# Putting normalised rows away in DRAM to lend their room to input weights, in a fused transformer-layer kernel

## The chip, the cores and the metric

One core of a Trainium2 chip runs the whole program. The time is the device time of one execution in microseconds (us). Before the change three runs gave 558.96, 558.40 and 556.82 us, a median of 558.4. The engines are named as the profile names them: PE (TensorE), DVE (VectorE), ACT (ScalarE), POOL (GpSimd) and SP (SyncE, which here only issues transfers).

## The reference

One layer of a diffusion backbone on 640 tokens of width 1024 (512 sample tokens and 128 prompt tokens): modulation, one input projection, windowed attention beside a gated short convolution, an output projection, a first LayerNorm, a mixture of 16 experts and a second LayerNorm. What the change touches is the part from the first LayerNorm on, cut here to one token group:

```python
xs = _layer_norm(ALPHA * xs + ga * mix, ln1_g[l], ln1_b[l])
xs = _layer_norm(ALPHA * xs + gf * _hier_moe(xs * (1 + cf) + sf, *moe_params),
                 ln2_g[l], ln2_b[l])

# in _hier_moe: each token goes to 2 of 16 experts
hid = jnp.einsum("nd,edf->nef", t, w_exp_in)        # w_exp_in  (16, 1024, 512)
a, up = jnp.split(hid, 2, axis=-1)
act = jax.nn.silu(a) * up * gate[:, :, None]
return jnp.einsum("nef,efd->nd", act, w_exp_out)    # w_exp_out (16, 256, 1024)
```

The output of the first LayerNorm (`xs` after line one, `x1` in the kernel) is needed twice: at once, for the router and the experts, and again at the very end as the residual. In between, the expert loop runs. All weights are float32: an expert has 2 MiB of input weights and 1 MiB of output weights.

## The kernel before

The program is written by hand for each engine, with semaphores between them; what stands in an engine's list is what it does, in that order.

**Precision.** Each float32 operand is split into a high part (an ACT copy to a rounded type, `w_hi`) and a rest (a DVE subtraction, `w_lo`), and each product is made of three matmuls (`three`, lines 1802 to 1804).

**First LayerNorm.** The five tiles of 128 tokens are worked in the order `T_ORDER` (prompt tile 4, then sample tiles 0 to 3). ACT writes the normalised rows back into `x1`, a view of the 20 KB per partition `g1` tile, and counts `s_xn`, one a tile. The gain and shift of that LayerNorm are not applied to `x1` yet; the modulated rows for the experts go to DRAM as `h2_dram` (in the trace `h_rows`).

**Expert loop.** Sixteen experts, one after the other, each on a capacity of 128 rows. For each expert POOL gathers its rows from `h2_dram` by index (L691, counted in `s_hg`), PE transposes them (`turn_rows`, L2205, eight matmuls an expert), ACT and DVE split them, PE multiplies by the input weights (`up_half`), ACT and DVE make silu times up, PE transposes and multiplies by the output weights (`down`), ACT copies the result (L1037) and POOL scatters it to DRAM (L698). Beside that ACT copies and DVE subtracts the weights of coming experts: L1003 and L1477 for half an expert's input weights, L1013 and L1549 for its output weights.

**Where input weights wait.** A half load is 1 MiB (128 partitions of 8 KB). Experts 0 and 1 have places of their own. From expert 2 on, halves go round a set of half homes: four in `raw`, and from expert 4 on a fifth in `uni`. Function `half_home` says which home, which semaphore and which count; `expert_in` (SP, L544) waits until the home's last user has been subtracted (`s_wlo` for first halves, `s_wlp` for second halves) and issues the load. Output weights (`expert_out`, SP, L568) have two homes, and the load for expert e waits until the rest of expert e - 2 is made (`s_olo`). All of these loads go through one hardware queue, SP's; the gathers and scatters go through POOL's.

**Order on SP.** SP's list is in program order, and an instruction that waits holds all behind it. In the loop: both halves of expert e, then the output weights of expert e - 2. One wait in the early part, `s_hg[1]`, holds SP until expert 1's rows have been gathered, since the output weights of expert 1 share a stretch of `uni` with what stood there before.

**Final stage.** When the last experts' weights have been used, SP loads the modulation rows (L596), ln2_g (L599), ln1_g and ln1_b (L601, L602) and ln2_b (L603). DVE multiplies each `x1` tile by ln1_g (L1774), adds ln1_b and sums each row (L1778); PE adds alpha times these rows to PSUM (`residual`, L2297). Once all scattered expert rows are in DRAM, SP loads them by token (L615), ACT and DVE weight them (L1126, L1734), and DVE goes through the closing pass (L1741, L1753) tile by tile; the outputs are stored.

Of the kernel before, what the change touches and what calls it, by code (L numbers as in the profile page):

```python
# [5 lines left out]
def build(nc, ins, outs):  # L6
# [11 lines left out]
    NS = ins["x_sample"].shape[1]  # L18
    NP = ins["x_prompt"].shape[1]
    D = ins["x_sample"].shape[2]  # L20
    TOK = NS + NP
    P = 128
# [12 lines left out]
    NE = ins["w_expert_in"].shape[1]  # L35
# [3 lines left out]
    CH = 512  # L39
# [33 lines left out]
    with ctx:  # L73
# [3 lines left out]
        def sem(name):  # L77
            return ctx.enter_context(nc.semaphore(name))
# [8 lines left out]
        raw = sb("raw", [P, 2, KD * CH])  # L87
        g1 = sb("g1", [P, NT * D])
        uni = sb("uni", [P, UNI])
# [25 lines left out]
        def dram(name, shape, dt=fp32):  # L115
            return nc.dram_tensor(name, shape, dt, kind="Internal").ap()

        def dap(t, offset, pattern):
            return bass.AP(tensor=t.tensor, offset=offset, ap=pattern)
# [3 lines left out]
        bias_dram = dram("bias_windows", (HEADS * CB, 3 * TW))  # L123
        mod_dram = dram("mod_rows", (4 * KD * 2, P))
        h2_dram = dram("h2_rows", (TOK, D))
        y_dram = dram("expert_rows", (2 * PAGE, D))


# [3 lines left out]
        x1 = x_nat  # L132
# [31 lines left out]
        ln1_b = uni[:, 4 * D:5 * D]  # L164
        ln_t = [uni[:, 6224:6224 + D], uni[:, 9520:9520 + D]]
        h2_held = [strips(v) for v in (uni[:, D:2 * D], uni[:, 3 * D:4 * D], uni[:, 2 * D:3 * D], uni[:, 4 * D:5 * D],
                                       uni[:, 5200:5200 + D])]
        fifth = uni[:, 9520:9520 + 4 * CH]
        h2_T = uni[:, 10544:10544 + D].rearrange("p (k t) -> p k t", k=KD)
        rt = uni[:, 9520:10240]  # L170
        group_logits = uni[:, 7760:7760 + P]
# [4 lines left out]
        x1_shift = uni[:, 10240:10240 + D]  # L176
# [60 lines left out]
        SLOT, NTH, LAST, LOADS = {}, {}, {}, [[], []]  # L237
        for c in STREAM:
            b = 1 if c == ("w", NW - 1) or c[0] == "a" else 0
# [3 lines left out]

        SUM0 = [0, 4, 8, 12, 12 + NT, 16 + NT, 20 + NT]

        E0 = 2 * NW
        LAST_HI_AT = [1, 2, 3, 4]
        CONV_HI_AT = [5, 7, 8, 9]
# [56 lines left out]
        s_mhi = sem("mix_hi_ready")  # L305
        s_mlo = sem("mix_lo_ready")
        s_vec = [sem("ln1_vectors_loaded_sample"), sem("ln1_vectors_loaded_prompt")]
        s_xr = [sem("x_reloaded_sample"), sem("x_reloaded_prompt")]
        s_wrl = sem("router_weights_and_biases_loaded")
        s_mo = sem("mix_out_ready")  # L310
        s_mor = sem("mix_out_read")
# [2 lines left out]
        s_xn = sem("normed_ready")  # L314
# [4 lines left out]
        s_zero = sem("zeros_ready")  # L319
        s_g0h = sem("first_rows_hi_half_ready")  # L320
        s_g0l = sem("first_rows_lo_half_ready")
        s_x1b = sem("x1_shift_loaded")
        s_o0 = sem("first_expert_one_hot_ready")
        s_h2t = sem("h2_transposed")
        s_h2c = sem("h2_T_ready")
# [44 lines left out]
        s_aid = sem("alpha_identity_ready")  # L370
        s_x1 = sem("x1_ready")
        s_xg = sem("x1_times_gain")
        s_x1g = sem("x1_gain_loaded")
        s_sq = sem("squares_summed")
        s_fz = sem("final_rows_with_residual")
        s_fu = sem("final_rows_times_gain")
# [19 lines left out]

        def half_home(e, h):

            if e < 4:
                return raw[:, e % 2, 4 * h * CH:4 * (h + 1) * CH], s_raw[e % 2][h], 16 * (len(LOADS[e % 2]) + 1)  # L400
            i = 2 * (e - 4) + h
            if i % 5 == 0:
                return fifth, s_small, 64 + 16 * (i // 5 + 1)
            b, hh = divmod(i % 5 - 1, 2)
            return raw[:, b, 4 * hh * CH:4 * (hh + 1) * CH], s_raw[b][hh], 16 * (len(LOADS[b]) + i // 5 + 2)

        def w_slot(t, i):
            return t[:, i % 2, :].rearrange("p (k n) -> p k n", k=KD)
# [40 lines left out]
        def _(sp):  # L449
# [76 lines left out]

            def expert_in(e, h):
                home, landed, _ = half_home(e, h)
                i = 2 * (e - 4) + h
                if e == 3:  # L530

                    sp.wait_ge(s_h2, 1 if h == 0 else H2)
                elif i == 0:

                    sp.wait_ge(s_lp, NT)
                    sp.wait_ge(s_xn, NT)
                elif i > 0:
                    before_e, before_h = (2 + (i - 1) // 2, (i - 1) % 2) if i < 5 else (4 + (i - 5) // 2, (i - 5) % 2)
                    if before_h == 0:
                        sp.wait_ge(s_wlo, before_e + E0 + 1)  # L540
                    else:
                        sp.wait_ge(s_wlp, before_e + 1)
                src = we_in[e].rearrange("(p k) n -> p k n", p=P)
                sp.dma_start(home.rearrange("p (k n) -> p k n", k=4), src[:, 4 * h:4 * h + 4, :]).then_inc(landed, 16)  # L544

            def first_in(e, h):

                if e == 0:
                    sp.wait_ge(s_mo0, 1)
                else:  # L550
                    sp.wait_ge(s_mo, NT)
                src = we_in[e].rearrange("(k p) n -> p k n" if e == 0 else "(p k) n -> p k n", p=P)
                sp.dma_start(w_place[:, e, :].rearrange("p (k n) -> p k n", k=KD)[:, 4 * h:4 * h + 4, :],
                             src[:, 4 * h:4 * h + 4, :]).then_inc((s_raw3, s_x)[e][h], 16)

            def expert_out(e):
                slot = e % 2
                if e < 2:

                    sp.wait_ge(s_h2, H2)  # L560
                    sp.wait_ge(s_h2t, NT)
                    sp.wait_ge(s_h2s[2 * e], 16)
                    if e == 1:
                        sp.wait_ge(s_h2s[1], 16)
                        sp.wait_ge(s_hgt, 1)
                else:
                    sp.wait_ge(s_olo, e - 1)
                sp.dma_start(raw_o[:, slot, :].rearrange("p (k n) -> p k n", k=2),  # L568
                             we_out[e].rearrange("(p k) n -> p k n", p=P)).then_inc(s_rawo[slot], 16)
# [6 lines left out]
            for e in range(2):  # L576
                for h in range(2):
                    first_in(e, h)
            expert_out(0)
            expert_in(3, 1)  # L580
            expert_in(4, 0)
            sp.wait_ge(s_hg[1], 16)
            expert_out(1)
            expert_out(2)
            expert_in(4, 1)
            for e in range(5, NE + 2):

                if e < NE:
                    expert_in(e, 0)
                    expert_in(e, 1)  # L590
                expert_out(e - 2)

            sp.wait_ge(s_wlo, E0 + NE - 1)
            sp.wait_ge(s_wlp, NE - 1)
            for j in range(2):
                sp.dma_start(fin_v[:, j, :].rearrange("p (s c) -> p s c", s=KD),  # L596
                             dap(mod_dram, (3 * KD * 2 + j) * P, [[0, P], [2 * P, KD], [1, P]])).then_inc(s_fv, 16)
            sp.wait_ge(s_wlo, E0 + NE)
            sp.dma_start(fin_v[:, 2, :], dap(ins["ln2_g"], 0, [[0, P], [1, D]])).then_inc(s_fv, 16)  # L599
            sp.wait_ge(s_hgt, NE - 1)  # L600
            sp.dma_start(x1_gain, dap(ins["ln1_g"], 0, [[0, P], [1, D]])).then_inc(s_x1g, 16)  # L601
            sp.dma_start(x1_shift, dap(ins["ln1_b"], 0, [[0, P], [1, D]])).then_inc(s_x1b, 16)  # L602
            sp.dma_start(fin_v[:, 3, :], dap(ins["ln2_b"], 0, [[0, P], [1, D]])).then_inc(s_fv, 16)  # L603
            sp.wait_ge(s_olo, NE)
            sp.wait_ge(s_slot, 1)
# [565 lines left out]
        def _(dve):  # L1171
# [596 lines left out]
                                           op1=ALU.add).then_inc(s_finl, 1)  # L1768

            V.tensor_scalar(alpha_id, ident, ALPHA, None, ALU.mult).then_inc(s_aid, 1)  # L1770
            dve.wait_ge(s_x1g, 16)
            dve.wait_ge(s_xn, NT)
            for t in T_ORDER:
                V.tensor_tensor(x1[:, t, :], x1[:, t, :], x1_gain, ALU.mult).then_inc(s_xg, 1)  # L1774
            dve.wait_ge(s_x1b, 16)
            dve.wait_ge(s_xg, NT)
            for n, t in enumerate(T_ORDER):
                V.tensor_tensor_reduce(out=x1[:, t, :], in0=x1[:, t, :], in1=x1_shift, scale=1.0, scalar=0.0, op0=ALU.add,  # L1778
# [587 lines left out]
```

## Time and profile before

| what | value |
|---|---|
| median of three runs | 558.4 us (556.82 to 558.96) |
| the profiled execution, its own time | 558.92 us |
| its span in the trace | 557.1 us |
| PE busy | 511.5 us, 92% of the span |
| DVE busy | 436.9 us, 78% |
| ACT busy | 272.5 us, 49% |
| DMA moved | 138.17 MB, 248 GB/s on the mean |
| expert input loads through SP (L544) | 25 of 1 MiB |
| output-weight loads (L568) | 16 of 1 MiB, 11.8 us to landing on the median |

A busy share is a mean over stages that have different limits. The DMA line of the page, a digit for each fortieth of the span, shows how far they differ: stretches at 9 stand beside stretches at 0 and 1. So the argument reads the stretches one by one: from about 352 to 394 us the expert loop starts, to 512 it runs in its regular form, and from 514 the final stage follows. In the answers below, `g` is the tile `g1`, `uni` and `raw` are the tiles of those names, and the names in DRAM are `h_rows` (`h2_dram`) and `expert_rows` (`y_dram`).

### The profile page before, as it was taken

What the parts mean: (1) busy time and instruction counts of PE and PEld (TensorE: products, weight loads), DVE (VectorE), ACT (ScalarE), POOL (GpSimd) and SP (SyncE); (2) the same over time, 40 slices, a digit from 0 to 9 for tenths busy, and PEclk for the clock granted to TensorE, in tenths of its full rate; (3) what the DMA queues carried; (4) which work ended last, traced back from release to release, by engine and by line L of the source; (5) the groups of instructions that cost most, each with busy time, mean ns of one, the idle gap of its engine ahead of it and who ended that gap; (6) DMA issues with size and microseconds to landing.
All of it is one profiled execution on the core that took longest, in us unless ns stands there. A gap on an engine that the chain in (4) does not pass through costs nothing.

```text
span 557.1 us, 8093 instructions
## 1 busy us (share of the span) xinstructions
PE 511.5 (92%) x3141; PEld 420.7 (76%) x3142; DVE 436.9 (78%) x703; ACT 272.5 (49%) x378; POOL 107.5 (19%) x114
## 2 busy tenths in 40 slices
PE   4999999999999997999999999999999999999660
PEld 1579999997799995777787788877888887777220
DVE  3127899989698804997569978979999989887895
ACT  2336502012131314997602215649888888784273
POOL 0005800003000001231000000213534253422311
PEclk9999999999999999999999999999999999999895
DMA  8997996628876551229099119677999999959578
GB/s 299 387 387 228 227 347 191 235 92 253 313 235 238 181 123 38 60 59 246 20 354 322 42 56 370 246 273 264 384 388 391 394 382 375 361 223 320 197 254 165
DMA packets 55743, 138.17 MB, mean 248 GB/s; under 512 B 8311, under 2 KB 17074, under 8 KB 49816
## 3 DMA queue, kind: packets, MB, share of 16 engines
q1 hardware_dynamic: 43704, 114.87, 58.8%
q0 software_dynamic: 9120, 20.80, 12.5%
q10 hardware_dynamic: 2880, 1.98, 1.2%
q8 instruction: 25, 0.41, 0.3%
q14 instruction: 14, 0.11, 0.1%
HBM read 127.61 MB, written 18.10 MB: 262 GB/s over the span
## 4 chain that ended last, share of the span: by engine, by line
PE 45%; DVE 26%; DMA 13%; issue 9%; ACT 5%; POOL 1%; SPq 0%; POOLq 0%; DVEq 0%; ACTq 0%
DMA uni<-in_w_expert_out 9%; PE PS L1900 7%; PE PS L1901 7%; PE PS L1905 7%; PE PS L1802 5%; PE PS L1804 5%; PE PS L1803 5%; DVE uni L1233 4%; DVE act_lo L1549 2%; DVE PS L1343 2%; PE PS L1829 2%; DMA raw<-in_w_ada 2%; DVE uni L1359 2%; PE PS L1822 1%; ACT act_hi L1013 1%
## 5 line engine op out<-in xcount | busy, mean ns | idle before, releaser
L1802 PE MATMUL PS<-w_hi,act_hi 128*128 128x512 f32 x256 | 103.6, 405 | 1.5 <-DVE act_lo L1570 0.9
L1804 PE MATMUL PS<-w_hi,act_lo 128*128 128x512 f32 x256 | 100.1, 391 | 0.0
L1803 PE MATMUL PS<-w_lo,act_hi 128*128 128x512 f32 x256 | 99.9, 390 | 0.0
L1900 PE MATMUL PS<-act_hi,w_hi 128*128 128x320 f32 x320 | 97.6, 313 | 0.2 <-issue 0.2
L1901 PE MATMUL PS<-act_lo,w_hi 128*128 128x320 f32 x320 | 96.3, 309 | 0.0
L1233 DVE SCALAR_TENSOR_TENSOR uni<-raw,uni 128x512 f32<-128x512 f32 x112 | 75.2, 750 | 0.0
L1905 PE MATMUL PS<-act_hi,w_lo 128*128 128x320 f32 x320 | 72.9, 309 | 0.0
L1900 PEld LDWEIGHTS PS<-act_hi,w_hi 128*128 128x128 f32 x320 | 60.1, 188 | 4.1 <-issue 2.8
L1901 PEld LDWEIGHTS PS<-act_lo,w_hi 128*128 128x128 f32 x320 | 60.1, 188 | 0.0
L1802 PEld LDWEIGHTS PS<-w_hi,act_hi 128*128 128x128 f32 x256 | 48.2, 188 | 13.6 <-issue 2.6
L1804 PEld LDWEIGHTS PS<-w_hi,act_lo 128*128 128x128 f32 x256 | 48.0, 188 | 10.5
L758 ACT ACTIVATE w_hi<-raw 128x2048 fp32r<-128x2048 f32 x14 | 26.4, 1914 | 58.5 <-PE PS L1905 49.6
L1803 PEld LDWEIGHTS PS<-w_lo,act_hi 128*128 128x128 f32 x256 | 48.2, 188 | 8.8
L1905 PEld LDWEIGHTS PS<-act_hi,w_lo 128*128 128x128 f32 x320 | 53.5, 188 | 0.0
L1477 DVE TENSOR_TENSOR w_lo<-raw,w_hi 128x2048 fp32r<-128x2048 f32 x23 | 52.6, 2285 | 0.8 <-ACT w_hi L1003 0.6
L698 POOL DMA_INDIRECT expert_rows<-uni,cols x15 | 31.0, 2069 | 80.2 <-ACT uni L1037 80.2
L1003 ACT ACTIVATE w_hi<-raw 128x2048 fp32r<-128x2048 f32 x23 | 44.0, 1915 | 0.0
L1549 DVE TENSOR_TENSOR act_lo<-uni,act_hi 128x2048 fp32r<-128x2048 f32 x14 | 32.1, 2290 | 7.3 <-ACT act_hi L1013 7.3
L671 POOL DMA_DIRECT2D uni<-bias_windows x24 | 15.6, 660 | 111.9 <-DVE small L1343 111.4
L1199 DVE TENSOR_TENSOR w_lo<-raw,w_hi 128x2048 fp32r<-128x2048 f32 x14 | 31.6, 2288 | 5.7 <-ACT w_hi L758 5.6
L1343 DVE CUSTOM_DVE_ANT_1 PS<-PS,uni 128x512 f32<-128x512 f32 x32 | 21.4, 711 | 15.7 <-issue 15.7
L691 POOL DMA_INDIRECT uni<-h_rows,cols x15 | 27.1, 1810 | 32.5 <-PE PS L2205 16.2
(275 smaller groups left out, 889.2 us busy)
## 6 DMA issues: line engine op xcount, KB each, us to landing
raw<-in_w_expert_in SPq DMA_DIRECT2D x23, 1024.0 KB, 12.8
raw<-in_w_ada SPq DMA_DIRECT2D x20, 1024.0 KB, 7.5
uni<-in_w_expert_out SPq DMA_DIRECT2D x16, 1024.0 KB, 11.8
raw<-in_w_in SPq DMA_DIRECT2D x12, 1024.0 KB, 7.8
uni<-in_w_expert_in SPq DMA_DIRECT2D x5, 1024.0 KB
uni<-expert_rows SPq DMA_DIRECT2D x10, 512.0 KB, 7.4
uni<-in_w_ada SPq DMA_DIRECT2D x4, 1024.0 KB, 14.5
raw<-in_w_out SPq DMA_DIRECT2D x4, 1024.0 KB, 6.2
```

The lines of the kernel that those rows point to most:

```text
L1003: nc.scalar.activation(w_hi[:, b, half], loaded, ACT.Copy).then_inc((s_whi, s_whp)[h], 1)
L1199: V.tensor_tensor(w_lo[:, i % 2, half], raw[:, SLOT["w", i], half], w_hi[:, i % 2, half].bitcast(fp32), ALU.subtract).then_inc(s_wlo, 1)
L1233: V.scalar_tensor_tensor(out=acc, in0=w, scalar=cond[:, k, j:j + 1], in1=acc, op0=ALU.mult, op1=ALU.add).then_inc(s_adl, 1)
L1343: V.tensor_tensor_reduce(out=s2, in0=s2, in1=rows_b, scale=-1.0, scalar=3.0e38, op0=ALU.add, op1=ALU.min, accum_out=nmax[:, v % 2, 4 * sid ...
L1477: V.tensor_tensor(w_lo[:, b, half], loaded, w_hi[:, b, half].bitcast(fp32), ALU.subtract).then_inc((s_wlo, s_wlp)[h], 1)
L1549: V.tensor_tensor(ol, raw_o[:, b, :].rearrange("p (k n) -> p k n", k=2), oh.bitcast(fp32), ALU.subtract).then_inc(s_olo, 1)
L1802: T.matmul(out, lh, rh, start=first, stop=False)
L1803: T.matmul(out, lh, rl, start=False, stop=False)
L1804: return T.matmul(out, ll, rh, start=False, stop=last)
L1900: T.matmul(out, a, h_hi[:, k, sl], start=f, stop=False)
L1901: T.matmul(out, a, h_lo[:, k, sl], start=False, stop=False)
L1905: mm = T.matmul(out, b, h_hi[:, k, sl], start=False, stop=l)
```

## The change

The sample tiles of `x1` (0 to 3, 2 MiB) are stored to a new DRAM tensor `x1_rows` during the expert loop, two tiles at a time, and loaded back at its end. The prompt tile stays. The room of each pair of tiles in `g1` (8 KB a partition) is one more half home, so there are seven from expert 4 on: `raw` (four), `g1` first pair, the old fifth in `uni`, `g1` second pair. The ring is counted from expert 2. SP's list changes accordingly.

```diff
-        fifth = uni[:, 9520:9520 + 4 * CH]
+        loan = [uni[:, 9520:9520 + 4 * CH], g1[:, 0:4 * CH], g1[:, 4 * CH:8 * CH]]
...
         def half_home(e, h):
-            if e < 4:
-                return raw[:, e % 2, 4 * h * CH:4 * (h + 1) * CH], s_raw[e % 2][h], 16 * (len(LOADS[e % 2]) + 1)
...
+            turn, i = divmod(2 * (e - 2) + h, HOMES)
+            if i == 4:
+                return loan[1], s_xr[0], 16 * (turn + 2)
+            if i == 5:
+                return loan[0], s_small, 64 + 16 * (turn + 1)
+            if i == 6:
+                return loan[2], s_xr[1], 16 * (turn + 2)
+            b, hh = divmod(i, 2)
+            return raw[:, b, 4 * hh * CH:4 * (hh + 1) * CH], s_raw[b][hh], 16 * (len(LOADS[b]) + turn + 1)
...
+            def x1_away(j):
+                sp.wait_ge(s_xn, 2 * j + 3)
+                sp.dma_start(x1_dram[2 * j * P:2 * (j + 1) * P, :].rearrange("(t p) d -> p t d", p=P),
+                             x1[:, 2 * j:2 * j + 2, :]).then_inc(s_x1b, 16)
+            def x1_back(j):
+                sp.wait_ge(s_x1b, 32 + 16 * j)
+                sp.dma_start(x1[:, 2 * j:2 * j + 2, :],
+                             x1_dram[2 * j * P:2 * (j + 1) * P, :].rearrange("(t p) d -> p t d", p=P)).then_inc(s_x1b, 16)
+            x1_away(0)
             expert_out(0)
             expert_in(3, 1)
             expert_in(4, 0)
+            expert_in(4, 1)
             sp.wait_ge(s_hg[1], 16)
+            x1_away(1)
             expert_out(1)
+            expert_in(5, 0)
             expert_out(2)
-            expert_in(4, 1)
-            for e in range(5, NE + 2):
-                if e < NE:
-                    expert_in(e, 0)
-                    expert_in(e, 1)
-                expert_out(e - 2)
+            expert_in(5, 1)
+            for e in range(6, NE):
+                expert_in(e, 0)
+                if 10 <= e <= 13:
+                    expert_out(e - 3)
+                expert_in(e, 1)
+                if e < 10:
+                    expert_out(e - 3)
+                elif e >= 13:
+                    expert_out(e - 2)
+            expert_out(NE - 2)
+            expert_out(NE - 1)
...
+            x1_back(0)
             sp.wait_ge(s_wlo, E0 + NE)
             sp.dma_start(fin_v[:, 2, :], dap(ins["ln2_g"], 0, [[0, P], [1, D]])).then_inc(s_fv, 16)
+            sp.wait_ge(s_wlp, NE)
+            x1_back(1)
             sp.wait_ge(s_hgt, NE - 1)
             sp.dma_start(x1_gain, dap(ins["ln1_g"], 0, [[0, P], [1, D]])).then_inc(s_x1g, 16)
-            sp.dma_start(x1_shift, dap(ins["ln1_b"], 0, [[0, P], [1, D]])).then_inc(s_x1b, 16)
+            sp.dma_start(x1_shift, dap(ins["ln1_b"], 0, [[0, P], [1, D]])).then_inc(s_x1g, 16)
...
-            dve.wait_ge(s_x1g, 16)
+            dve.wait_ge(s_x1g, 32)
+            dve.wait_ge(s_x1b, 64)
             dve.wait_ge(s_xn, NT)
             for t in T_ORDER:
                 V.tensor_tensor(x1[:, t, :], x1[:, t, :], x1_gain, ALU.mult).then_inc(s_xg, 1)
-            dve.wait_ge(s_x1b, 16)
```

In `expert_in` the waits follow the new ring: expert 4's first half waits for the first store to have landed (`s_x1b` 16), expert 5's first half for the second (`s_x1b` 32), and from the eighth half of the ring on each load waits for the half seven places earlier.

SP's list at the start of the expert loop, before, from the loads of expert 1's input weights (L553) on:

```order
L553 DMA w_lo_before_subtraction<-in_w_expert_in 128x2048 [waits mix_out_ready] x2
L568 DMA uni<-in_w_expert_out 128x2048 [waits h2_tile_0_stored,h2_transposed,h2_ready]
L544 DMA raw<-in_w_expert_in 128x2048 [waits h2_ready]
L544 DMA uni<-in_w_expert_in 128x2048 [waits normed_ready,logits_by_group_ready]
L568 DMA uni<-in_w_expert_out 128x2048 [waits h2_tile_2_stored,h2_tile_1_stored,h2_transposed,rows_transposed_for_expert,h2_ready,rows_gathered_1]
L568 DMA uni<-in_w_expert_out 128x2048 [waits expert_out_w_lo_ready]
L544 DMA raw<-in_w_expert_in 128x2048 [waits w_lo_ready]
L544 DMA raw<-in_w_expert_in 128x2048 [waits expert_w_lo_second_half_ready]
```

The same place after the change; `x_rows` is the new DRAM tensor, `g` the `g1` tile:

```order
L561 DMA w_lo_before_subtraction<-in_w_expert_in 128x2048 [waits mix_out_ready] x2
L590 DMA x_rows<-g 128x2x1024 [waits normed_ready]
L576 DMA uni<-in_w_expert_out 128x2048 [waits h2_tile_0_stored,h2_transposed,h2_ready]
L552 DMA raw<-in_w_expert_in 128x2048 [waits h2_ready]
L552 DMA g<-in_w_expert_in 128x2048 [waits x1_rows_put_away_or_back]
L552 DMA uni<-in_w_expert_in 128x2048 [waits normed_ready,logits_by_group_ready]
L590 DMA x_rows<-g 128x2x1024 [waits normed_ready,rows_gathered_1]
L576 DMA uni<-in_w_expert_out 128x2048 [waits h2_tile_1_stored,h2_tile_2_stored,rows_transposed_for_expert,h2_transposed,h2_ready]
L552 DMA g<-in_w_expert_in 128x2048 [waits x1_rows_put_away_or_back]
L576 DMA uni<-in_w_expert_out 128x2048 [waits expert_out_w_lo_ready]
L552 DMA raw<-in_w_expert_in 128x2048 [waits w_lo_ready]
L552 DMA raw<-in_w_expert_in 128x2048 [waits expert_w_lo_second_half_ready]
```

Two stores and two loads into `g` have come in; the first store stands ahead of expert 0's output weights, the second between the wait for expert 1's gathered rows and expert 1's output weights.

SP's list at the end of the loop, before, from the last three loads of output weights to ln2_b:

```order
L568 DMA uni<-in_w_expert_out 128x2048 [waits expert_out_w_lo_ready] x3
L596 DMA raw<-mod_rows 128x8x128 [waits expert_w_lo_second_half_ready,w_lo_ready]
L596 DMA raw<-mod_rows 128x8x128
L599 DMA raw<-in_ln_g 128x1024 [waits w_lo_ready]
L601 DMA uni<-in_ln_g 128x1024 [waits rows_transposed_for_expert]
L602 DMA uni<-in_ln_b 128x1024
L603 DMA raw<-in_ln_b 128x1024
```

And after the change:

```order
L576 DMA uni<-in_w_expert_out 128x2048 [waits expert_out_w_lo_ready] x3
L626 DMA raw<-mod_rows 128x8x128 [waits expert_w_lo_second_half_ready,w_lo_ready]
L626 DMA raw<-mod_rows 128x8x128
L596 DMA g<-x_rows 128x2x1024 [waits x1_rows_put_away_or_back]
L630 DMA raw<-in_ln_g 128x1024 [waits w_lo_ready]
L596 DMA g<-x_rows 128x2x1024 [waits x1_rows_put_away_or_back,expert_w_lo_second_half_ready]
L634 DMA uni<-in_ln_g 128x1024 [waits rows_transposed_for_expert]
L635 DMA uni<-in_ln_b 128x1024
L636 DMA raw<-in_ln_b 128x1024
```

Both loads back stand ahead of ln1_g and ln1_b, which keep their places otherwise.

## Rows read from the trace of the kernel before

**Rows 1.** The page's chain that ended last: share of the span by engine.

```profile
PE 45%; DVE 26%; DMA 13%; issue 9%; ACT 5%; POOL 1%; SPq 0%; POOLq 0%; DVEq 0%; ACTq 0%
```

**Rows 2.** Windows: stretch, busy PE, PEld, DVE, ACT, POOL; clock, DMA share, GB/s.

```profile
390.00:400.00 10.00, 10.00 (x51) 8.19 (x50) 9.86 (x12) 8.47 (x8) 5.09 (x3) 1.00 0.98 388
430.00:440.00 10.00, 10.00 (x51) 8.43 (x50) 9.68 (x10) 8.84 (x8) 3.69 (x3) 1.00 1.02 393
...
460.00:470.00 10.00, 9.45 (x46) 7.82 (x46) 8.65 (x8) 7.76 (x8) 4.05 (x2) 1.00 1.01 373
...
500.00:510.00 10.00, 10.00 (x45) 8.04 (x44) 8.42 (x9) 6.70 (x7) 2.25 (x1) 1.00 0.87 283
```

**Rows 3.** Timeline of PE, transposes L2205: start us, duration us, what.

```profile
363.53 1.04 PE L2205 MATMUL PS<-const,uni 128*128 128x128 f32 x8
...
437.20 1.06 PE L2205 MATMUL PS<-const,uni 128*128 128x128 f32 x8
446.54 1.06 PE L2205 MATMUL PS<-const,uni 128*128 128x128 f32 x8
...
497.01 1.06 PE L2205 MATMUL PS<-const,uni 128*128 128x128 f32 x8
```

**Rows 4.** Timeline of ACT, output-weight copies L1013; in brackets the idle before.

```profile
379.41 1.92 ACT L1013 ACTIVATE act_hi<-uni 128x2048 fp32r<-128x2048 f32 x1
...
445.53 1.92 ACT L1013 ACTIVATE act_hi<-uni 128x2048 fp32r<-128x2048 f32 x1 [0.71 <-DMA uni<-in_w_expert_out]
...
455.92 1.91 ACT L1013 ACTIVATE act_hi<-uni 128x2048 fp32r<-128x2048 f32 x1 [1.68 <-DMA uni<-in_w_expert_out]
```

**Rows 5.** Source view of L568, the one load issued at 430.30.

```profile
DMA to landing us min/median/max: 15.2/15.2/15.2
```

**Rows 6.** Windows over the start of the expert loop, columns as in rows 2.

```profile
352.00:358.00 6.00, 5.73 (x47) 5.28 (x47) 5.83 (x13) 2.66 (x4) 0.00 (x0) 1.00 0.73 264
358.00:364.00 6.00, 6.00 (x29) 4.96 (x30) 5.38 (x7) 2.98 (x4) 3.20 (x3) 1.00 0.49 129
364.00:370.00 6.00, 5.34 (x27) 4.04 (x26) 5.97 (x7) 3.53 (x6) 0.99 (x1) 1.00 0.92 353
370.00:380.00 10.00, 9.50 (x48) 7.66 (x47) 6.30 (x6) 6.34 (x6) 0.99 (x1) 1.00 0.54 172
380.00:394.00 14.00, 13.42 (x68) 10.77 (x66) 13.86 (x15) 12.29 (x11) 8.36 (x4) 1.00 0.95 336
```

**Rows 7.** Timeline of DVE, end of the loop and final stage.

```profile
498.06 2.29 DVE L1549 TENSOR_TENSOR act_lo<-uni,act_hi 128x2048 fp32r<-128x2048 f32 x1 [0.60 <-ACT act_hi L1013]
...
514.36 5.76 DVE L1774 TENSOR_TENSOR g<-g,uni 128x1024 f32<-128x1024 f32 x5
...
526.12 0.17 DVE L1781 TENSOR_SCALAR small<-small 128x5 f32<-128x5 f32 x1
527.50 1.28 DVE L1734 SCALAR_TENSOR_TENSOR uni<-uni,gates 128x1024 f32<-128x1024 f32 x1 [1.21 <-DMA uni<-expert_rows]
```

**Rows 8.** Timeline of SP's transfer issues (start us, us in issuing).

```profile
352.95 0.33 SPq L544 DMA_DIRECT2D uni<-in_w_expert_in  x1
...
362.25 0.83 SPq L568 DMA_DIRECT2D uni<-in_w_expert_out  x2
...
505.73 0.59 SPq L602 DMA_DIRECT2D uni<-in_ln_b  x1
```

**Rows 9.** Source view of L691, the first gather, issued at 358.04.

```profile
DMA to landing us min/median/max: 4.2/4.2/4.2
```

**Rows 10.** Source view of L691, the third gather, issued at 365.34.

```profile
DMA to landing us min/median/max: 8.5/8.5/8.5
```

**Rows 11.** DMA issues of the page: all gathers, median us to landing.

```profile
uni<-h_rows,cols POOLq DMA_INDIRECT x15, 10.8
```

**Rows 12.** Source view of L568, expert 1's output weights, issued at 362.25.

```profile
DMA to landing us min/median/max: 7.8/7.8/7.8
```

**Rows 13.** DMA issues of 494 to 530: KB each, us to landing.

```profile
uni<-in_ln_b SPq DMA_DIRECT2D x1, 512.0 KB, 8.5
```

More of the change, by code:

```diff
@@ L125, in build @@
         h2_dram = dram("h2_rows", (TOK, D))
+        x1_dram = dram("x1_rows", (NS, D))
         y_dram = dram("expert_rows", (2 * PAGE, D))
@@ L244, in build @@
         SUM0 = [0, 4, 8, 12, 12 + NT, 16 + NT, 20 + NT]
+        HOMES = 7
         E0 = 2 * NW
@@ L307, in build @@
         s_vec = [sem("ln1_vectors_loaded_sample"), sem("ln1_vectors_loaded_prompt")]
-        s_xr = [sem("x_reloaded_sample"), sem("x_reloaded_prompt")]
+        s_xr = [sem("x_reloaded_sample_or_first_lent_half_home_loaded"), sem("x_reloaded_prompt_or_second_lent_half_home_loaded")]
         s_wrl = sem("router_weights_and_biases_loaded")
@@ L321, in build @@
         s_g0l = sem("first_rows_lo_half_ready")
-        s_x1b = sem("x1_shift_loaded")
+        s_x1b = sem("x1_rows_put_away_or_back")
         s_o0 = sem("first_expert_one_hot_ready")
@@ L372, in build @@
         s_xg = sem("x1_times_gain")
-        s_x1g = sem("x1_gain_loaded")
+        s_x1g = sem("x1_gain_and_shift_loaded")
         s_sq = sem("squares_summed")
@@ L397, in half_home @@
         def half_home(e, h):
-            if e < 4:
-                return raw[:, e % 2, 4 * h * CH:4 * (h + 1) * CH], s_raw[e % 2][h], 16 * (len(LOADS[e % 2]) + 1)
[L401 to L405, printed above, removed]
+            turn, i = divmod(2 * (e - 2) + h, HOMES)
[7 more added lines that the diff above has]
+            return raw[:, b, 4 * hh * CH:4 * (hh + 1) * CH], s_raw[b][hh], 16 * (len(LOADS[b]) + turn + 1)
         def w_slot(t, i):
@@ L528, in expert_in @@
                 home, landed, _ = half_home(e, h)
-                i = 2 * (e - 4) + h
+                i = 2 * (e - 2) + h
                 if e == 3:
                     sp.wait_ge(s_h2, 1 if h == 0 else H2)
-                elif i == 0:
+                elif i == 4:
+                    sp.wait_ge(s_x1b, 16)
+                elif i == 5:
                     sp.wait_ge(s_lp, NT)
                     sp.wait_ge(s_xn, NT)
-                elif i > 0:
-                    before_e, before_h = (2 + (i - 1) // 2, (i - 1) % 2) if i < 5 else (4 + (i - 5) // 2, (i - 5) % 2)
+                elif i == 6:
+                    sp.wait_ge(s_x1b, 32)
+                elif i >= HOMES:
+                    before_e, before_h = 2 + (i - HOMES) // 2, (i - HOMES) % 2
                     if before_h == 0:
```

## The prediction

> **What bounds the kernel now.** I began with the chain that ended last: PE 45%, DVE 26%, DMA 13% [rows 1]. The reader is to see that no one engine owns the end, so the question is which wait ends last in each stretch that the edit touches. There are three: the start of the expert loop (352 to 394 us), its second half (446 to 497), and the final stage, from 514.
>
> Second half of the loop: the windows show PE busy for all of 430 to 440 with a DMA share of 1.02, and 9.45 of 10 us in 460 to 470 with 1.01 [rows 2]. The per-expert transposes of PE (L2205) pace the loop: 437.20 to 446.54 is 9.34 us for one expert; 446.54 to 497.01 is 50.47 us for five [rows 3]. Five at 9.34 would be 46.70, so 3.8 us are lost there. ScalarE shows to whom: its copy of the output weights (L1013) waits 0.71 and 1.68 us for a transfer at 445.53 and 455.92 [rows 4], and one load issued at 430.3 lands 15.2 us later [rows 5]. The loop is PE's until about 446 and the DMA queue's after it; the queue falls behind because PE's pace asks for more than it moves.
>
> Start of the loop: the DMA share is 0.73, 0.49, 0.92, 0.54 and 0.95 in the five stretches from 352 to 394 [rows 6]. Idle DMA time: 6 x 0.27 + 6 x 0.51 + 6 x 0.08 + 10 x 0.46 + 14 x 0.05 = 10.5 us.
>
> Final stage: DVE multiplies the rows by the gain from 514.36, has them summed by 526.29, then waits 1.21 us for the expert rows and starts its closing pass at 527.50 [rows 7]. The x1 work has only 1.2 us of slack.
>
> **The change part by part.** A load of 1 MiB costs 2.7 us of the queue (1.049 MB at the 388 to 393 GB/s of a full window [rows 2]).
>
> *Two more half homes.* From expert 4 on each input half is loaded two half loads earlier, 5.4 us of queue time moved forward. SP waits for the same releases as before, but what it then issues belongs to the next expert.
>
> *Putting away.* Two stores of 1 MiB, 5.4 us more. Together 10.8 us of queue time is pushed into a stretch with 10.5 us idle. If it all fits, the queue is at most 0.3 us behind the old backlog once PE reaches its pace, with two loads less to do: 5.4 us of lead for 3.8 us of loss. If none of the idle time were used, the lead would be 5.4 - 10.8 = -5.4 us and the loss would stay. I take the full fit, because each wait put in stands beside loads already queued. The output weights are what was late, and for experts 7 to 10 they now stand ahead of one more input half; that is another 2.7 us for them. Loop: -3.8 us, ends 0 and -3.8 (PE cannot go below 9.34), with 0.3 for the remainder.
>
> *What the early queue costs.* SP issued the half for the fifth home at 352.95 [rows 8]. Now a store and one more load are queued by then, so the SP queue is full for 5.4 us longer, over 358 to about 363.4. In that gap the gather for expert 1 ran: issued 358.0, landed after 4.2 us, at 362.2 [rows 9]; PE transposes those rows at 363.53, straight behind a matmul [rows 3]. It has 1.3 us of slack. Bounds: nothing if it still takes 4.2; the gather issued at 365.3, beside two weight loads, took 8.5 [rows 10], so landing at 366.5 and 3.0 us of delay; with the median of all fifteen gathers, 10.8 [rows 11], 368.8 and 5.3 us. Nearest is the 8.5 one, which had competition throughout; mine has it for 5.4 of some 8.5 us, so 4.3 x 5.4 / 8.5 = 2.7 us more, landing at 364.9: 1.5 us late. Behind these rows stand expert 1's first matmuls and everything of PE after them, so it carries through. SP also waits for this gather (it issues at 362.25 [rows 8]); behind it stand the second store, expert 1's output weights (needed at 379.41 [rows 4]), the half for the last new home and expert 2's output weights. Expert 1's weights then land one store (2.7 us) and 1.5 us later than before, and their load took 7.8 us from 362.2 [rows 12], so about 374: hidden by 5 us.
>
> The Trainium skill (DMA: Bandwidth & Descriptors, "Queues, rings and completion order") has each DMA engine take turns between its queues a packet at a time. An estimate from that rule halves the gather's rate: its 512 KB takes 1.35 us more, it lands at 363.6, and the delay is about 0.1 us in place of 1.5. The 8.5 us of [rows 10] speak against so mild a share; by the rule the total below would be 558.6.
>
> *x1_away(0)* waits for three normalised tiles. They are ready long before; SP reaches it behind expert 1's loads. Cost nothing on its own: the next load in line waits for a later event.
>
> *Bringing back.* Two loads of 1 MiB stand in the tail, one ahead of ln2_g, one ahead of ln1_g and ln1_b: 5.4 us of queue, and DVE now waits for both vectors and both returns. Before, ln1_b was issued at 505.7 and landed after 8.5, at 514.2 [rows 8, 13]. The queue is full from 506 to 514 and has no idle gap behind the earlier loads, so ln1_b lands at 519.6. One thing shortens this: DVE's 0.60 us wait before L1549 at 498.06 [rows 7], which held back the last output-weight load, goes. So 519.0, and the multiplications start 4.7 us later than at 514.36. 1.2 of it is slack: +3.5. Lower end 0 (the returns ride free), upper end 5.4 + some 1 us where reading back runs slower than a weight load. The cover that is gone is the wait for expert rows; what is late next is DVE's own x1 work, with PE's residual matmuls behind it. The later y loads wait for the multiplications too, but have two tiles queued ahead.
>
> **Sum.** -3.8 + 0.3 + 1.5 + 3.5 = +1.5 us. The profiled execution took 558.92 (span 557.1 and 1.8 around it), 0.5 above the median of the three runs; its sum gives 560.4, and against the median of 558.4 I forecast 560.0.
>
> **The rivals.**
> *A, the tail takes it all in (faster).* For: DMA is at 283 GB/s over 500 to 510 [rows 2], so it isn't full throughout; ln1_b may slip 1.8 us before DVE's closing pass moves. Against: the part of that window ahead of 504 is before the issues in question, and 2 MiB don't fit in 1.8 us. Time: -3.8 + 0.3 + 1.5 = -2.0, 556.4; with a gather that isn't late, 554.9.
> *B, the gather of expert 1 is late by its full loaded time (slower).* One place, PE's transposes at 363.53; it decides as soon as landing passes 363.4. At 8.5 us the total is +3.0, 561.4; at 10.8 it is +5.3, 563.7. For: both loaded rows. Against: the extra queue drains while it runs.
> *C, the loop keeps its DMA bound.* If the second store's wait for the gather and the last new home's wait for the store leave gaps, the 10.8 us don't fit and the loop gains nothing; then -3.8 falls away, the early delay is hidden in it, and the tail costs 3.5 to 4: 562 to 562.4. For: the chain of gather, store and load has three landings in a row. Against: SP puts an output-weight load between each.
> That the change doesn't do what it says I give no chance: the homes exist in the order of issue.
>
> **How the numbers follow.** The likeliest case (cancelling terms, 557.5 to 562) 0.48; A 0.16; B 0.24; C 0.12. What a measurement here can tell from no change is about 0.5%, 2.8 us: below 555.6 faster, above 561.2 slower. Faster: most of A, 0.14. Slower: nearly all of B and C and a sixth of the likeliest case, 0.40. Same: 0.46. Range: 554.9 (A with a timely gather) to 564.0 (B at its end).
>
> **What would show it.** Right: L2205 periods of 9.34 us to the end of the loop and no DMA wait at L1013 past 445; the first L2205 group moved from 363.53 to about 365; DVE's L1774 group starting about 5 us after the last expert's work instead of at once, with no DMA wait ahead of L1734. Wrong: periods above 10 us after 446 (C), a PE wait of over 3 us for the first gather (B), or x1 work that starts as soon as DVE is free (A). A transfer latency at out weights that falls well under 15 us without a shorter loop would break my reading of what bounds it.

## The result, and the profile after

The changed kernel takes 561.41 us (median of 8 runs, 559.07 to 562.88), the kernel before 558.27 beside it (8 runs). The ratio is 1.0051 with a 95% interval of 1.0031 to 1.0070: 1.7 to 3.9 us slower. The profiled execution took 561.11, its span is 559.3 (557.1 before). The forecast of 560.0 and its range, 554.9 to 564.0, held the time, but one term of the sum was too high and another too low. The time lies 0.2 us above the 561.2 from which on the prediction counted it as slower (a chance of 0.40).

Half of the edit did what it was meant to. These are the transposes that pace the loop, from PE's timeline of the changed kernel (start, duration):

```profile
363.29 1.04 PE L2238 MATMUL PS<-const,uni 128*128 128x128 f32 x8
...
446.32 1.05 PE L2238 MATMUL PS<-const,uni 128*128 128x128 f32 x8
...
493.00 1.06 PE L2238 MATMUL PS<-const,uni 128*128 128x128 f32 x8
```

From 446.32 to 493.00 is 46.68 us for five experts, 9.34 each, where [rows 3] had 50.47. First to last takes 129.71 us in place of 133.48. In this execution ACT's copy of output weights waits for no transfer any more (its timeline; [rows 4] has the waits):

```profile
444.48 1.90 ACT L1046 ACTIVATE act_hi<-uni 128x2048 fp32r<-128x2048 f32 x1
...
491.17 1.91 ACT L1046 ACTIVATE act_hi<-uni 128x2048 fp32r<-128x2048 f32 x1
```

The output-weight load issued at 430.1 takes 12.0 us, where the one issued at 430.3 took 15.2 in [rows 5] (source view of L576, that issue alone):

```profile
DMA to landing us min/median/max: 12.0/12.0/12.0
```

And the idle transfer time of [rows 6] has been filled (windows; the last three columns are the granted clock, the DMA share and GB/s):

```profile
352.00:358.00 6.00, 5.73 (x46) 5.24 (x45) 5.86 (x12) 2.65 (x4) 0.20 (x1) 1.00 1.03 428
358.00:364.00 6.00, 6.00 (x31) 4.98 (x30) 5.37 (x7) 2.83 (x4) 3.00 (x3) 1.00 0.72 234
...
370.00:380.00 10.00, 9.47 (x48) 7.70 (x48) 6.30 (x6) 6.59 (x6) 0.99 (x1) 1.00 0.93 368
```

The other half of the edit gave back more than that. SP's issues at the end of the loop, with the two fetches of rows (L596) first and third:

```profile
496.91 3.34 SPq L596 DMA_DIRECT2D g<-x_rows  x1
500.30 0.46 SPq L630 DMA_DIRECT2D raw<-in_ln_g  x1
506.72 0.36 SPq L596 DMA_DIRECT2D g<-x_rows  x1
507.12 0.47 SPq L634 DMA_DIRECT2D uni<-in_ln_g  x1
507.63 0.43 SPq L635 DMA_DIRECT2D uni<-in_ln_b  x1
```

SP stands still from 500.8 to 506.7. The second fetch waits for `s_x1b` at 48, and only the first fetch's own landing brings the count there (issued at 496.91, it takes 9.7 us, to 506.6). ln1_g and ln1_b stand behind it. DVE then pays (its timeline; answers [rows 7]):

```profile
510.00 0.23 DVE L1803 TENSOR_SCALAR uni<-const 128x128 f32<-128x128 f32 x1 [0.73 <-issue]
517.36 5.77 DVE L1808 TENSOR_TENSOR g<-g,uni 128x1024 f32<-128x1024 f32 x5 [7.13 <-DMA uni<-in_ln_b]
...
529.01 0.17 DVE L1814 TENSOR_SCALAR small<-small 128x5 f32<-128x5 f32 x1
529.22 1.28 DVE L1767 SCALAR_TENSOR_TENSOR uni<-uni,gates 128x1024 f32<-128x1024 f32 x1
...
536.57 0.16 DVE L1443 RECIPROCAL small<-small 128x1 f32<-128x1 f32 x1 [0.71 <-ACT small L1186]
```

The bracket at L1808 holds the loss: DVE stands 7.13 us for a vector of 512 KB. The closing pass (L1767) starts without a wait, so nothing but DVE's x1 work sets it. Counted from the last transposes, the multiplications start 24.4 us later (17.35 before) and the closing pass 36.2 (30.5 before): 3.8 us won, 0.2 from an earlier start, 5.7 lost, and 0.5 more behind the closing pass's start (it takes 30.1 to the end of the span, 29.6 before), where DVE now waits 0.71 at L1443. That makes 2.2, and the spans differ by 2.2.

One caution for all traces here: the first transposes start anywhere from 361.3 to 363.5 us, in kernels that are the same up to there (the changed kernel itself: 363.29 and, profiled again, 361.67). Spans of single executions can't be compared to better than that; stretches counted from the first or last transposes come closer, but they aren't exact either. The changed kernel, profiled twice, takes 129.71 and 129.73 us for the loop, 24.36 and 22.97 from the last transposes to the multiplications, and 66.3 and 66.0 from the last transposes to the end of the span (60.1 before). So the final stage costs 5.9 to 6.2 us, of which the start of the multiplications shows 5.6 to 7.0. The loop of the changed kernel is run unchanged in e1, e2, e5 and e10 too, and there takes 129.68 to 130.75 us.

### The profile page after: what moved, and what is told of

Its sections match the earlier page's. It is cut to its first block, busy times and chain, and to the rows that moved or that the text cites. A ratio compares the mean times of both kernels' runs of the same rounds, so it can differ in the third digit from the quotient of the medians.

```text
span 559.3 us, 8098 instructions
## 1 busy us (share of the span) xinstructions
PE 508.9 (91%) x3142; PEld 421.3 (75%) x3142; DVE 437.7 (78%) x703; ACT 273.2 (49%) x378; POOL 98.0 (18%) x114
## 3 DMA queue, kind: packets, MB, share of 16 engines
HBM read 129.71 MB, written 20.20 MB: 268 GB/s over the span
## 4 chain that ended last, share of the span: by engine, by line
PE 54%; DVE 25%; issue 8%; DMA 7%; ACT 3%; SPq 1%; POOL 0%; DVEq 0%; POOLq 0%; ACTq 0%
PE PS L1835 8%; PE PS L1837 7%; PE PS L1836 7%; PE PS L1933 7%; PE PS L1934 7%; PE PS L1938 7%; DVE uni L1266 4%; DVE PS L1376 2%; PE PS L1862 2%; DMA raw<-in_w_ada 2%; PE PS L2238 2%; DMA g<-x_rows 2%; DMA uni<-in_ln_b 2%; DVE uni L1392 2%; PE PS L2330 2%
## 5 line engine op out<-in xcount | busy, mean ns | idle before, releaser
L1933 PEld LDWEIGHTS PS<-act_hi,w_hi 128*128 128x128 f32 x320 | 60.1, 188 | 4.1 <-issue 3.2
L1934 PEld LDWEIGHTS PS<-act_lo,w_hi 128*128 128x128 f32 x320 | 60.1, 188 | 0.0
L791 ACT ACTIVATE w_hi<-raw 128x2048 fp32r<-128x2048 f32 x14 | 26.4, 1914 | 58.2 <-PE PS L1938 47.8
L731 POOL DMA_INDIRECT expert_rows<-uni,cols x15 | 27.1, 1804 | 81.4 <-ACT uni L1070 81.4
L1510 DVE TENSOR_TENSOR w_lo<-raw,w_hi 128x2048 fp32r<-128x2048 f32 x16 | 36.6, 2286 | 1.0 <-ACT w_hi L1036 0.6
L1232 DVE TENSOR_TENSOR w_lo<-raw,w_hi 128x2048 fp32r<-128x2048 f32 x14 | 31.6, 2287 | 5.4 <-ACT w_hi L791 5.4
L1036 ACT ACTIVATE w_hi<-raw 128x2048 fp32r<-128x2048 f32 x16 | 30.6, 1911 | 0.0
L724 POOL DMA_INDIRECT uni<-h_rows,cols x15 | 23.6, 1572 | 34.1 <-PE PS L2238 19.4
```

Source lines behind the costliest of these rows:

```text
L1036: nc.scalar.activation(w_hi[:, b, half], loaded, ACT.Copy).then_inc((s_whi, s_whp)[h], 1)
L1232: V.tensor_tensor(w_lo[:, i % 2, half], raw[:, SLOT["w", i], half], w_hi[:, i % 2, half].bitcast(fp32), ALU.subtract).then_inc(s_wlo, 1)
L1510: V.tensor_tensor(w_lo[:, b, half], loaded, w_hi[:, b, half].bitcast(fp32), ALU.subtract).then_inc((s_wlo, s_wlp)[h], 1)
L1933: T.matmul(out, a, h_hi[:, k, sl], start=f, stop=False)
L1934: T.matmul(out, a, h_lo[:, k, sl], start=False, stop=False)
```

## The experiments

In this order: what the final stage costs and why, what the loop gains and why, and the early queue. "Loop" is first to last transposes, "to x1" is from the last transposes to DVE's multiplications, and the last column goes on to the end of the span; all three are from the one profiled execution.

| run | time, us | ratio to before (95%) | loop, us | to x1, us | last transposes to end, us |
|---|---|---|---|---|---|
| before | 558.3 | | 133.48 | 17.35 | 60.1 |
| changed | 561.4 | 1.0051 (1.0031 to 1.0070) | 129.71 | 24.36 | 66.3 |
| e9, changed again | 560.4 | 1.0039 (1.0013 to 1.0064) | 129.73 | 22.97 | 66.0 |
| e1, fetches together | 557.4 | 0.9988 (0.9973 to 1.0004) | 130.75 | 22.32 | 64.6 |
| e10, the same again | 557.1 | 0.9994 (0.9976 to 1.0012) | 129.92 | 20.88 | 63.5 |
| e2, nothing fetched | 553.9 | 0.9939 (0.9916 to 0.9961) | 130.20 | 17.14 | 60.3 |
| e5, x1 first | 555.2 | 0.9957 (0.9942 to 0.9973) | 129.68 | 17.15 | 60.1 |
| e7, away and back alone | 564.4 | 1.0120 (1.0091 to 1.0149) | 132.95 | 24.81 | 66.9 |
| e3, outputs in turn | 564.8 | 1.0106 (1.0077 to 1.0135) | 135.33 | 23.12 | 66.6 |
| e4, five homes, outputs ahead | 555.6 | 0.9956 (0.9942 to 0.9970) | 130.64 | 17.40 | 61.2 |
| e8, outputs further ahead | 558.3 | 0.9994 (0.9976 to 1.0012) | 133.88 | 17.13 | 61.0 |
| e6, two more stores | 564.4 | 1.0110 (1.0073 to 1.0146) | 130.62 | 23.97 | 66.9 |

### The final stage: a wait, and the bytes

**e1 and e10, the second fetch doesn't wait for the first.**

```diff
-                sp.wait_ge(s_x1b, 32 + 16 * j)
+                sp.wait_ge(s_x1b, 32)
```

> The second pair of rows is fetched back without waiting for the first pair to land (both wait only for the two stores). Theory W (a wait): the final stage of the changed kernel loses most by the second fetch's wait for the first one's landing, which held SP from 500.8 to 506.7 us and ln1_g and ln1_b behind it. Then the second fetch is issued near 501, ln1_b lands near 515, DVE's multiplications start near 515 in place of 517.4, and the time falls by about 2.2 us, to 559.2. Rival B (bytes): the two extra MiB in the queue are the cost; then ln1_b still lands near 517, DVE starts at 517.4 and the time stays at 561.4.

Measured: 557.4 us. SP's issues in e1 no longer stop:

```profile
498.72 3.32 SPq L596 DMA_DIRECT2D g<-x_rows  x1
502.08 0.53 SPq L630 DMA_DIRECT2D raw<-in_ln_g  x1
502.71 0.47 SPq L596 DMA_DIRECT2D g<-x_rows  x1
503.23 0.52 SPq L634 DMA_DIRECT2D uni<-in_ln_g  x1
503.79 0.43 SPq L635 DMA_DIRECT2D uni<-in_ln_b  x1
```

The time fell by more than the multiplications moved, so both kernels ran again beside each other on one chip.

> The changed kernel, run beside the next one on one chip. Both theories: 561.4 within 1 us, 3 us above the kernel before.

> The changed kernel with the second fetch back not waiting for the first one's landing, beside the changed kernel on the same chip. Theory: DVE's multiplications start 2.8 us earlier after the last transposes (21.6 in place of 24.4 us), so the time is 2.8 us under the changed kernel, 558.6. Rival: the first measurement (557.4, 4.0 under) was the true difference and something besides the start of the multiplications is gained.

Measured: 560.4 and 557.1, 3.3 apart, where the two profiled executions differ by 2.1 us in "to x1" (22.97 and 20.88) and by 2.0 in the first pair (24.36 and 22.32). The wait is a cause and costs 2.0 to 2.1 us of DVE's start; the expectation of 2.8 was too high for that. From the last transposes to the end the pairs differ by 1.7 and 2.5 us. The medians say 3.3 to 4.0, and where the rest comes from stays open: the profiled executions don't show it. With the chain gone, DVE still waits for the vector (DVE's timeline of e10):

```profile
512.46 1.23 DVE L1808 TENSOR_TENSOR g<-g,uni 128x1024 f32<-128x1024 f32 x1 [3.65 <-DMA uni<-in_ln_b]
```

**e2, nothing is fetched back.**

```diff
-            x1_back(0)
...
-            x1_back(1)
...
-            dve.wait_ge(s_x1b, 64)
+            dve.wait_ge(s_x1b, 32)
```

> The stored rows are never fetched back (the residual of the sample tokens is therefore built from other data); everything else as changed. Theory: the whole loss is in the final stage and the loop gains 4 us. Then DVE's multiplications start at once, near 510.2 us, the closing pass is set by the expert rows instead and starts near 524.4 (527.5 before, 529.2 changed), and the time is about 555.2, 3.1 under the kernel before. Rival: putting the rows away costs the expert loop something that the profile of one run hides; then the time stays above 557.

This kernel leaves out the stored rows, so its residual is built from other data, and only its time is read. Measured: 553.9, and DVE's multiplications start straight behind the work ahead of them:

```profile
508.65 0.23 DVE L1801 TENSOR_SCALAR uni<-const 128x128 f32<-128x128 f32 x1 [0.73 <-issue]
508.79 1.22 DVE L1806 TENSOR_TENSOR g<-g,uni 128x1024 f32<-128x1024 f32 x1
```

So the whole loss is in the fetching back: the medians of this and the changed kernel are 7.5 us apart, and from the last transposes to the end it takes 60.3 us, like the kernel before. Putting the rows away costs nothing that can be seen.

**e5, what DVE needs first is loaded first.** The fetches as in e1, and a new order (names in brackets stand for loads, and only the waits that come in are shown):

```diff
+            x1_back(0)
+            sp.wait_ge(s_hgt, NE - 1)
+            (ln1_g)
+            sp.wait_ge(s_wlp, NE)
+            x1_back(1)
+            sp.wait_ge(s_wlo, E0 + NE)
+            (ln1_b)
             (modulation rows, two loads)
-            x1_back(0)
             (ln2_g)
-            x1_back(1)
-            (ln1_g)
-            (ln1_b)
             (ln2_b)
```

> Seven half homes as changed; both fetches wait only for the stores, and the final loads are issued in the order first pair, ln1_g, second pair, ln1_b, then modulation rows, ln2_g, ln2_b. Theory: what DVE needs first comes first and lands by 507, DVE's multiplications start at once (17.2 us after the last transposes, 24.4 in the changed kernel), the closing pass is set by the expert rows again, and the time is 554.5, near the 553.9 of the kernel that fetches nothing back. Rival: the modulation rows, now last, land after DVE's closing pass wants them (about 525 us), and the time is 557 or more.

Measured: 555.2. The bytes are the same as in e1, and DVE waits for none of them; the expert rows set the closing pass again:

```profile
509.81 0.23 DVE L1803 TENSOR_SCALAR uni<-const 128x128 f32<-128x128 f32 x1 [0.73 <-issue]
509.96 1.22 DVE L1808 TENSOR_TENSOR g<-g,uni 128x1024 f32<-128x1024 f32 x1
...
523.25 1.28 DVE L1767 SCALAR_TENSOR_TENSOR uni<-uni,gates 128x1024 f32<-128x1024 f32 x1 [1.48 <-DMA uni<-expert_rows]
```

As placed, the 2 MiB cost 5.0 us of "to x1" in e1 (22.32 against 17.35) and 3.5 in e10 (20.88), and none when they stand ahead of loads that are needed later. The modulation rows moved behind them as well, and ln1_b no longer stands behind these either; how much each of the two moves is worth was not run apart. The rival, late modulation rows, isn't seen.

### The loop: the order of loads and the homes

**e7, rows away and back, but five homes and the old order.** The two stores and the two fetches (with their waits) stand at the places of the change; `half_home` and the order of loads are as before.

> The kernel before with the two stores and the two fetches back at the places of the change, but with five half homes and the old order of loads. Theory: the two stores go into idle transfer time, so the loop is as before (last transposes within 0.7 us of 497.0); the final stage starts its multiplications 7 us later than 514.4, near 521.4, and the time is 558.3 + 5.9 = 564.2. Rival: the stores add 5.4 us of queue that come out at the late output weights: last transposes at 499 or later, and the time 566 or more.

Measured: 564.4. The loop takes 132.95 us, 0.5 under the kernel before, which is within what one loop varies by; so the stores do hide in idle transfer time. DVE's wait in the final stage is the changed kernel's:

```profile
519.63 1.23 DVE L1793 TENSOR_TENSOR g<-g,uni 128x1024 f32<-128x1024 f32 x1 [7.47 <-DMA uni<-in_ln_b]
```

**e3, seven homes, output weights in turn.**

```diff
                 expert_in(e, 0)
-                if 10 <= e <= 13:
-                    expert_out(e - 3)
                 expert_in(e, 1)
-                if e < 10:
-                    expert_out(e - 3)
-                elif e >= 13:
-                    expert_out(e - 2)
+                expert_out(e - 3)
+            expert_out(NE - 3)
             expert_out(NE - 2)
             expert_out(NE - 1)
```

> Seven half homes as changed, but output weights always stand behind both input halves of the expert three later (no moving ahead for experts 10 to 13 and the last). Theory H+O (homes and order both needed): in the changed kernel output weights 6 land 1.1 us before they are copied, and the queue loses 1.04 us an expert, so without the moves the copies wait again from output weights 8 on; the last transposes start at 496 to 498 instead of 493.0, the gain of the loop is mostly gone and the time is 564 to 565. Rival H (homes alone): the last transposes stay at 493.0 and the time at 561.4.

Measured: 564.8, and a loop of 135.33 us: 2.4 longer than e7, which has neither the homes nor the order. ACT waits for output weights from two experts earlier on than in [rows 4], first at 426.31, and for 9.9 us in all, where the kernel before has 7.7 in all. One of its waits:

```profile
436.83 1.91 ACT L1042 ACTIVATE act_hi<-uni 128x2048 fp32r<-128x2048 f32 x1 [1.81 <-DMA uni<-in_w_expert_out]
```

More homes put more input halves into one queue ahead of the output weights that are urgent: here both halves of expert e stand ahead of the output weights of e - 3, before it was those of e - 2. Without the moves they make the loop slower.

**e4, five homes, output weights half a step ahead.** Nothing put away; the kernel before with this:

```diff
                 if e < NE:
                     expert_in(e, 0)
-                    expert_in(e, 1)
+                    if e < 10:
+                        expert_in(e, 1)
                 expert_out(e - 2)
+                if 10 <= e < NE:
+                    expert_in(e, 1)
```

> The kernel before (five half homes, no rows put away) with one thing of the change: from expert 10 on the output weights of expert e - 2 are issued ahead of the second input half of expert e. Theory O (the order carries the loop's gain): output weights 8 to 13 land one load, 3.45 us, earlier in the queue against waits of 0.7 to 1.7 us, the transposes keep 9.34 us for most of the loop, first to last transposes take 130.5 to 131.5 us (133.5 before, 129.7 changed), and the time is 555.5 to 556.5. Theory H (the homes carry it): with five homes the input halves now come late, first to last stay at 133 or more and the time at 558 or above.

Measured: 555.6, ratio 0.9956 (0.9942 to 0.9970). It beats both kernels, and as far as these runs can tell it equals e5. The loop takes 130.64 us. Three waits for output weights remain near its end, at 470.88, 481.45 and 491.01, and four for input halves, of 0.19 to 0.93 us, stand between them. Three of the seven:

```profile
470.88 1.92 ACT L1016 ACTIVATE act_hi<-uni 128x2048 fp32r<-128x2048 f32 x1 [0.23 <-DMA uni<-in_w_expert_out]
...
477.81 1.93 ACT L1006 ACTIVATE w_hi<-uni 128x2048 fp32r<-128x2048 f32 x1 [0.93 <-DMA uni<-in_w_expert_in]
...
481.45 1.91 ACT L1016 ACTIVATE act_hi<-uni 128x2048 fp32r<-128x2048 f32 x1 [0.81 <-DMA uni<-in_w_expert_out]
```

So this order gives 2.8 us of loop on its own, with nothing put away. It isn't the changed kernel's order, which has output weights 7 to 10 one half further back than the kernel before (output weights 7 stand behind the first half of expert 10, before behind the second of 9) and those from 11 on where they were. With seven homes the moves out of e3's turn are worth 5.6 us, 135.33 to 129.71. Whether homes with moves give more than e4's order isn't shown. Against the changed kernel's 129.71 it would be 0.9, but the same loop takes 130.75 in e1, where it has waits again (ACT's timeline of e1; another of 0.82 follows at 492.98):

```profile
464.68 1.91 ACT L1046 ACTIVATE act_hi<-uni 128x2048 fp32r<-128x2048 f32 x1 [1.56 <-DMA uni<-in_w_expert_out]
```

**e8, further ahead.** The same, and from expert 13 on the output weights stand ahead of both halves.

```diff
-                if e < NE:
+                if e < 13:
                     expert_in(e, 0)
-                    expert_in(e, 1)
+                if e < 10:
+                    expert_in(e, 1)
                 expert_out(e - 2)
+                if 13 <= e < NE:
+                    expert_in(e, 0)
+                if 10 <= e < NE:
+                    expert_in(e, 1)
```

> Five half homes, nothing put away; output weights of e - 2 ahead of the second input half from expert 10 on, and ahead of both from 13 on. Theory O (order is what the loop needed): the copies of output weights 11 to 13, which still waited for transfers with the smaller move, no longer do; first to last transposes take 129.8 us (130.6 with the smaller move, 133.5 before) and the time is about 0.8 us under the smaller move, 554.8. Rival: with five homes the input halves of experts 13 to 15, now behind, come late; first to last 131 or more and the time at 555.6 or above.

Measured: 558.3, my theory missed and the rival holds. The output weights are in time now and the input halves are not; ACT's copy of an input half waits 3.82 us, later ones 1.70 and 0.91:

```profile
472.33 1.92 ACT L1008 ACTIVATE w_hi<-raw 128x2048 fp32r<-128x2048 f32 x1 [3.82 <-DMA raw<-in_w_expert_in]
```

With five homes this move goes too far. Whether seven homes would bear it wasn't run: the changed kernel issues output weights 11 behind both halves of expert 13, as the kernel before does, and e8 issues them ahead of both.

### The early queue

**e6, two more stores ahead of SP's wait for the gather.**

```diff
             expert_in(4, 1)
+            for k in range(2):
+                sp.dma_start(dummy[k * 2 * P:(k + 1) * 2 * P, :].rearrange("(t p) d -> p t d", p=P),
+                             x1[:, 2:4, :]).then_inc(s_x1b, 16)
             sp.wait_ge(s_hg[1], 16)
```

with every later count of `s_x1b` raised by 32.

> The changed kernel with two more stores of 1 MiB (sample tiles 1 and 2 or 2 and 3 copied twice to a spare DRAM tensor) right behind the load of expert 4's second half, so that SP's queue stays full while expert 1's rows are gathered. Theory L (a full queue slows a gather as in the loaded rows): the gather takes 8 us or more from 357.8, lands past 366, and PE's first transposes start near 366.3 in place of 363.3. Theory S (queues take turns, a small cost): it takes under 6 us and PE isn't held. In both cases the stores' 5.4 us of queue come out at the output weights in the second half of the loop; time 564 or more.

Measured: the gather takes 8.1 us and PE is held, by 2.54 us:

```profile
365.63 1.97 PE L2242 MATMUL PS<-const,uni 128*128 128x128 f32 x8 [2.54 <-DMA uni<-h_rows,cols]
```

The same gather in the changed kernel (source view of L724, its first issue):

```profile
DMA to landing us min/median/max: 4.8/4.8/4.8
```

So a gather beside a full SP queue is slow (two runs, and the queue was kept full by stores), as theory L had it; in the changed kernel the queue isn't full long enough. The time is 564.4 us, 3 above the changed kernel, so the delay carries through. The second part of the expectation failed: the loop takes 130.62 us, as long as the changed loop does in e1, and ACT waits for no output weight.

## Why the prediction was right and where it was wrong

**The bound, and the loop's -3.8.** Right in size and place: 3.77 us by the transposes (2.7 to 3.8 over the six executions of this loop), periods of 9.34 to the end, no DMA wait at the copy. The 0.3 us of remainder isn't there in the changed kernel's own two. What I gave as its cause was incomplete. I wrote of a lead of 5.4 us from two loads less, and had the order only as a remark outside of the sum, and the wrong way round: for output weights 7 to 10 one more input half stands ahead of them than before, not behind them. e3 against e7 shows that two more homes with the output weights in turn cost 2.4 us, so the lead alone doesn't give the gain; e4 shows that an order of loads gives 2.8 without the homes.

**The early queue's +1.5.** Wrong, no delay was measured. The gather took 4.8 us (4.3 in e9 and 4.5 in e1), landed at 362.6, and PE's transposes came at 363.29 without a wait. The step that failed is the queue "full for 5.4 us longer, to about 363.4": I drained it at 388 GB/s, and it ran at 428 over 352 to 358 with a share of 0.72 in the stretch after. The bound of 8.5 us was right for a full queue (8.1 in e6). An estimate from the Trainium skill's rule of turns between queues (DMA: Bandwidth & Descriptors, "Queues, rings and completion order") had given a landing of 363.6 and 0.1 us of delay: nearer than mine for the changed kernel, while in e6 the gather took 3.9 us more than the 4.2 of the kernel before, where the estimate from equal turns gave 1.35.

**Bringing back, +3.5.** Right that the x1 work takes over the closing pass, wrong in size: the closing pass starts 5.7 us later, counted from the last transposes, and the end comes 6.2 later (5.9 in e9). The step that failed is "5.4 us of queue": I sized the fetches by their bytes and missed that one waits for the other's landing, though the diff shows `32 + 16 * j`. The bytes as placed cost 3.5 us (e10) to 5.0 (e1) of the start of the multiplications, about my 4.7; the wait is 2.0 to 2.1 on top. The slack of 1.2 us then was used up as I had it, and one cost more appeared: DVE waits 0.71 us at L1443 (1.80 in e9) for ACT, late in the closing pass. That PE's later x1 matmuls are behind this is likely from the order of work, and not shown.

**Sum.** -3.8 + 0 + 5.7 + 0.5 - 0.2 (start of the loop) = 2.2 against a forecast of 1.5. The early term was 1.5 too high, the remainder 0.3 and the start of the loop 0.2, and the final one was 2.7 too low (2.2 up to the closing pass, 0.5 behind it). That the forecast came within 1.4 us of the median is luck: two errors of opposite sign nearly cancelled.

**The rivals.** B fell with the gather. C fell with the periods of 9.34 us; e3 has the late output weights and a time above C's 562.4 (564.8), by the order of loads and not by gaps between the early ones. A fell as built, but e5 reaches its time (555.2, where A had 556.4) by another order of the final loads and without the wait.

## What to carry to other kernels

Where transfers share one queue, a home more is not a gain by itself: first ask which load is late, and put it ahead of the ones that are early; here that gave 2.8 us of loop with nothing put away, and one step further gave it all back. Data put away has to come back, and it comes back where slack is smallest: order the final loads by when each is first used, and read every wait's count to see whose landing it needs.

## What the runs showed of the hardware that I had not expected

The DMA engines moved 428 GB/s over 352 to 358 us in the changed kernel, where full windows of the kernel before had 388 to 393 over ten microseconds. Only loads were under way from SP by then: the first store was issued at 338.7 and took 12.9 us. What makes the difference stays open.

The same gather of 512 KB took 4.2 us in the kernel before, 4.3 to 4.8 in the changed one, whose queue was draining, and 8.1 in e6, whose queue was kept full.

PE is idle for 12.19 us ahead of its x1 matmuls at 524.54 in the changed kernel. Its granted clock is 0.85 in 516 to 518, 0.50 from 518 to 526, and 0.59 and 1.00 in the two stretches after. In the kernel before, the idle time is 5.08 us, up to 521.65; the clock still is 1.00 in 518 to 520, 0.91 in 520 to 522 and 0.50 in 522 to 524. The x1 matmuls of the final stage (sixteen, 8.65 us after and 8.80 before) run into the low level, 1.2 GHz, in both, so the longer idle time did not make them slower.

```profile
522.00:524.00 2.00, 0.00 (x0) 0.00 (x0) 1.97 (x2) 0.69 (x1) 0.00 (x0) 0.50 0.93 365
524.00:526.00 2.00, 1.46 (x2) 0.84 (x3) 2.00 (x5) 0.46 (x1) 0.00 (x0) 0.50 0.96 377
526.00:528.00 2.00, 2.00 (x4) 0.80 (x3) 2.00 (x5) 1.15 (x1) 0.00 (x0) 0.59 1.03 410
528.00:530.00 2.00, 2.00 (x6) 0.83 (x5) 1.93 (x4) 0.84 (x1) 0.00 (x0) 1.00 1.03 420
```

These are windows of the changed kernel, with the granted clock third from the end.
